# Recurrent gates one token group later, and the sigmoid's table loaded ahead of a wait

**Profiler page.** How to read it: one execution, slowest core, us unless ns; L and a number is a source line. 1 busy time by engine, 2 the same in 40 slices (tenths; PEclk the granted TensorE clock), 3 DMA queues, 4 the chain that set the end, 5 groups by cost and what they waited for, 6 DMA issues and landing times.

```text
span 1472.7 us, 25199 instructions
## 1 busy us (share of the span) xinstructions
PE 1365.7 (93%) x11028; PEld 591.2 (40%) x11028; DVE 670.5 (46%) x1235; ACT 278.1 (19%) x466; POOL 123.5 (8%) x76
## 2 busy tenths in 40 slices
PE   4899999979949999999999999999999999999992
PEld 3687776647823333333333333333333333333330
DVE  4546654442554353544535345353452534335344
ACT  5323454221510111011110101101010110101012
POOL 1222421211000000000000000000000000000000
PEclk9899999999959999999999999999999999999996
DMA  9521121676589999999999999999999999999984
GB/s 351 182 90 57 57 72 33 225 278 235 192 320 402 413 396 412 395 397 413 397 412 397 396 412 392 414 393 395 412 393 411 391 406 395 393 413 387 409 342 152
DMA packets 124275, 479.82 MB, mean 326 GB/s; under 512 B 11534, under 2 KB 13834, under 8 KB 107788
## 3 DMA queue, kind: packets, MB, share of 16 engines
q1 hardware_dynamic: 115234, 458.79, 79.3%
q0 software_dynamic: 3072, 10.49, 3.0%
q10 hardware_dynamic: 5866, 8.99, 2.0%
HBM read 464.59 MB, written 13.64 MB: 325 GB/s over the span
## 4 chain that ended last, share of the span: by engine, by line
PE 75%; DMA 10%; issue 6%; DVE 5%; ACT 2%; POOL 1%; SPq 0%; ACTq 0%; POOLq 0%; DVEq 0%
PE bank L1132 27%; PE bank L1137 14%; PE bank L1149 14%; PE bank L1154 7%; DMA late<-in_exp_up 3%; PE bank L369 3%; PE bank L371 3%; PE bank L370 3%; DMA raw<-in_w_out 2%; DMA arena<-in_exp_up 2%; DMA raw<-in_exp_up 2%; DMA raw<-in_ada_w 1%; PE bank L837 1%; PE bank L784 1%; PE bank L924 1%
## 5 line engine op out<-in xcount | busy, mean ns | idle before, releaser
L1132 PE MATMUL bank<-late,xs_t 128*32 128x512 f32 x1040 | 248.2, 594 | 7.2 <-DMA late<-in_exp_up 7.1
L1134 PE MATMUL bank<-late,xs_t 128*32 128x512 f32 x1040 | 246.0, 594 | 0.0
L1636 DVE SCALAR_TENSOR_TENSOR arena<-bank,gate,arena 64x512 f32<-64x512 f32 x64 | 73.3, 1145 | 288.0 <-ACT arena L726 286.0
L1588 DVE STREAM_TRANSPOSE arena<-arena 32x256 f32<-32x256 f32 x372 | 161.8, 435 | 71.9 <-PE bank L1154 66.1
L726 ACT ACTIVATE arena<-bank 64x512 f32<-64x512 f32 x64 | 37.7, 588 | 781.8 <-PE bank L1137 781.0
L1149 PE MATMUL bank<-late,arena 128*32 128x512 f32 x1280 | 153.0, 592 | 0.0
L1137 PE MATMUL bank<-late,xs_t 128*16 128x512 f32 x1040 | 137.8, 596 | 0.0
L1132 PEld LDWEIGHTS bank<-late,xs_t 128*32 128x32 f32 x1040 | 68.4, 110 | 161.3 <-issue 161.2
L1588 DVE STREAM_TRANSPOSE xs_t<-arena 32x256 f32<-32x256 f32 x192 | 83.5, 435 | 104.9 <-DMA arena<-xn_rows,slot_tok 102.1
L1132 PE MATMUL bank<-raw,xs_t 128*32 128x512 f32 x512 | 123.5, 599 | 3.1 <-DMA raw<-in_exp_up 2.2
L1134 PE MATMUL bank<-raw,xs_t 128*32 128x512 f32 x512 | 122.4, 600 | 0.0
(11 more groups left out here) (257 smaller groups left out, 1739.5 us busy)
## 6 DMA issues: line engine op xcount, KB each, us to landing
late<-in_exp_down SPq DMA_DIRECT2D x82, 1024.0 KB, 19.7
late<-in_exp_gate SPq DMA_DIRECT2D x65, 1024.0 KB, 21.2
late<-in_exp_up SPq DMA_DIRECT2D x65, 1024.0 KB, 21.2
raw<-in_exp_gate SPq DMA_DIRECT2D x32, 1024.0 KB, 20.1
raw<-in_exp_up SPq DMA_DIRECT2D x32, 1024.0 KB, 19.1
arena<-in_exp_gate SPq DMA_DIRECT2D x31, 1024.0 KB, 20.7
arena<-in_exp_up SPq DMA_DIRECT2D x31, 1024.0 KB, 20.7
raw<-in_ada_w SPq DMA_DIRECT2D x24, 1024.0 KB, 8.5
```

The costliest lines, as they stand in the source:

```text
L1132: mm(psum[banks[b]][32 * i:32 * i + 32, :], lat[i], g[:, j, c], start=first, stop=final)
L1134: mm(psum[banks[b]][64 + 32 * i:96 + 32 * i, :], lat[i], u[:, j, c], start=first, stop=final)
L1588: last = nc.vector.transpose(dst[:, :, 0:32], src[s0:s0 + 32, :].rearrange("p (k f) -> p k f", k=KT)[:, :, q:q + 32])
L1636: stt(hid_out(0, CAP_L, b), rows4(psum[banks[b]][64:128, :]), gate[64:128, p:p + 1], rows4(sgl[64:128, b, :]), ALU.mult, ALU.mult)
```

**Starting point.**

| What | Value |
|---|---|
| Median of 3 runs | 1478.9 us (1472.89 to 1480.43) |
| Span of the profiled execution | 1472.7 us |
| TensorE matmul busy | 1365.7 us, 93% |
| VectorE busy | 670.5 us, 46% |
| ScalarE busy | 278.1 us, 19% |
| GpSimd busy | 123.5 us, 8% |
| Gates' products (two groups of 32 matmuls) | first at 107.3 us, last at 229.3 us |
| Idle TensorE ahead of them, ended by the sigmoids | 11.2 us, 4 times (matmul and weight load counted) |
| Table loads of the sigmoid | 4, of 1283 ns each |

**Computes.**

```python
def _rglru_dir(x, wa, ba, wi, bi, lam, h0, reverse):
    xh = xf.reshape(bsz, n, LRU_HEADS, LRU_HEAD_DIM)
    r = jax.nn.sigmoid(jnp.einsum('bnhi,hij->bnhj', xh, wa.astype(jnp.float32)).reshape(bsz, n, w)
                       + ba.astype(jnp.float32))
    gi = jax.nn.sigmoid(jnp.einsum('bnhi,hij->bnhj', xh, wi.astype(jnp.float32)).reshape(bsz, n, w)
                        + bi.astype(jnp.float32))
    log_a = -LRU_C * r * jax.nn.softplus(-lam.astype(jnp.float32))
    a = jnp.exp(log_a)
    u = jnp.sqrt(-jnp.expm1(2.0 * log_a)) * gi * xf
...
    _, h = lax.associative_scan(_lin_combine, (a, u), reverse=reverse, axis=1)

def _mixer(h, lp, lru_h0, ret_s0, latent):
    proj = h @ lp['w_in']
    xl, yl, q, k, v, g = jnp.split(proj, IN_SPLITS, axis=-1)
    xl = _dwconv_centred(xl, lp['conv_w'], lp['conv_b'])
...
    out = jnp.concatenate([lru_out, ret_out], axis=-1) @ lp['w_out']
```

**Change tried.** The gates' step that stood behind group `u` stands behind group `u + 1` of the same half block, so the last step comes after the fifth group and the latent step 0 after the second. The transposes of the context (`turn_ctx`) stay behind the second group. On ScalarE a sigmoid of one column of the identity matrix, into a column of `sm` that nothing reads, stands ahead of the waits of each tile's first gates.

```diff
 S_FIN, S_MAX, S_SUM, S_REC, S_T, S_ST, S_O = 80, 88, 93, 98, 104, 112, 120
+S_IDLE = 126
 GATES_AT = {0: 0, 2: 1, 4: 2, 6: 3}
...
         def lru_gates_out(s):
             ct, ctxp, d = s // 4, s // 2 % 2, s % 2
+            if s % 4 == 0:
+                nc.scalar.activation(sm[:, S_IDLE:S_IDLE + 1], ident[:, 0:1], ACT.Sigmoid)
             act.wait_ge(gt_ps, s + 1)
             if s % 4 == 0:
                 if ct:
...
                 elif half:
                     last.then_inc(win_ps, 1)
-                if n - 4 in GATES_AT and u < 4:
-                    lru_gates(4 * GATES_AT[n - 4] + u)
+                if n - 4 in GATES_AT and u:
+                    lru_gates(4 * GATES_AT[n - 4] + u - 1)
                 if half == 0 and 1 <= bi <= 4 and u == 1:
                     turn_ctx(bi - 1)
```

**Forecast.** The half blocks form a loop through the scan's chain, without TensorE. Two loops growing about 1.3 us each, less 1.4 us gained in the first half block, sum to about +1 us: 1479.5 us, range 1473 to 1485.

**After the run.** Slower: a run takes 0.52% more time than it did.

The changed kernel is slower: 1484.29 us (median of 13 runs, 1479.89 to 1487.46) against 1478.39 us (13 runs, 1469.38 to 1481.98), a ratio of 1.0052 with a 95% interval of 1.0034 to 1.007. Ratios and intervals here are estimated from the single executions, so they aren't quotients of the medians (that quotient is 1.0040). The profiled execution has a span of 1482.4 us (1472.7 before).

What follows compares the result with a forecast made beforehand.

Steps and rivals of the forecast that it cites:

- the chain through the scan: From a tile's last sigmoids (161.94) through the scan to the next release (184.7): 22.8 us, without TensorE in it.
- the slow matmuls behind the wait: TensorE's slow matmuls behind the new wait on the second bank: 1.5 us added in each loop.
- TensorE would wait on the bank of the second group: TensorE reaches the group whose bank the rotary terms free about 4 us too early, at 177.5, and waits.
- the stalls that the change removes: TensorE's 2.60 us waits at the second latent pair in two half blocks, and one 2.25 us stall ahead of a context pair.
- What stands behind the wait: Four groups, two latent pairs, transposes, two context pairs and a sigmoid up to the last sigmoid: 16.6 us, against 16.7 before.
- each of the two loops grows by 1.3 us: Each half-block loop between last sigmoids gets about 1.3 us longer, from the new wait and slow matmuls.
- the first half block with gates gains 1.4 us: It gains 1.4 us: no 2.25 us stall, no slow group, one more group ahead of the last pair.
- the table load comes off a wait that no longer matters: ScalarE's 1.28 us sigmoid table load, moved early, leaves a wait that no longer matters.

**Why the prediction was wrong.**

The prediction gave 1479.5 us, range 1473 to 1485, and 0.86 for no change beyond 0.5%. The measured time of 1484.29 us lies inside that range, but the kernel is slower by 0.52%, with an interval (1.0034 to 1.007) that excludes no change. The ratio lies just past 0.5%, and since the interval also includes smaller changes, it isn't settled that the loss is over 0.5%. Two terms of the sum were wrong: the chain through the scan, held at a fixed length, and the slow matmuls behind the wait.

The main cause of the measured loss: the last context step of each tile stands behind the fifth group instead of the fourth. So 2.75 us of TensorE's work stand ahead of a tile's last sigmoids, and these start the chain (exponential, scan) whose end the next tile's gates need. Counted from the last sigmoids, TensorE is then one group further: it comes too early to a bank that VectorE frees only behind the scan, waits 6.16 us, and runs slow behind the wait (with fast scans this wait was 4.17 us, and 1.46 us with fast scans and the last step put back, so 2.7 us of it is the group and 2.0 us the slower scans; the rest comes with the first latent step, which had stood ahead of this bank's group). It also finishes the weights of the half block 2.75 us earlier, so ScalarE and GpSimd split the next weights earlier, and GpSimd's part falls onto the scan. With the last step alone put back behind the fourth group, and all else as changed, the wait was 1.46 us with the clock at 1.00 behind it, the scans were fast, the loop from tile to tile fell from 40.9 to 34.9 us, and the kernel took 1468.7 us (ratio to before 0.9931, interval 0.9909 to 0.9953).

Step by step:

- That TensorE would wait on the bank of the second group, in place of the stalls that the change removes: right. The wait is 6.16 us where 4 were computed; with the scans as fast as before it was 4.17.
- That the chain from the last sigmoids through exponential and scan takes the same 19.8 us to the rotary term (and 22.8 to the release of the next gates) as before the change: wrong, and the largest miss. It takes 21.8 us (123.87 to 145.64), since GpSimd's split of the next weights starts at 138.91, beside the scans, instead of at 143.06, and two scans take 1.42 and 2.21 us instead of 0.40 and 1.26. With GpSimd held until the rotary term behind the scan was done these two were 0.40 and 1.26 us again, the wait fell to 4.17 us, and the kernel took 1478.7 us (ratio 1.0028, 1.0009 to 1.0047). The prediction held the chain fixed because TensorE isn't in it; TensorE does set when GpSimd works beside it. The Trainium skill (SBUF — State Buffer, Who interferes with whom) says that a VectorE instruction with two inputs in SBUF contends with a GpSimd instruction that reads SBUF, that the port pair they share is an exclusive lock, and that issue order decides who is blocked. The trace agrees: the 128-element scan ends at 141.07, 0.28 us behind the end of GpSimd's split at 140.79, and the next 512-element scan ends at 143.20, 1.08 us behind the end of GpSimd's next instruction at 142.12; and the split, which began 0.46 us into the first scan, took 1.88 us itself instead of 1.29.
- The slow matmuls behind the new wait, sized at 1.5 us: too small. The group there takes 5.25 us instead of 2.75, so 2.5 us, with the granted clock at 0.50 to 0.52 for 5.3 us. The 1.5 came from the stalls of the kernel before; the slow matmuls behind its stall of 2.60 us did cost 1.7 us. Two waits of 4.17 us in one execution cost an estimated 1.6 and 3.0 us, so what sets this time stays open.
- What stands behind the wait, 16.6 us of groups, products and a sigmoid: right. Without the slow clock's 2.5 us, the 19.2 us that were measured leave 16.7. Moving the first latent step alone back ahead of the wait took 1.8 and 2.4 us off the two loops and brought the kernel to 1479.1 us (ratio 1.0016, 1.0001 to 1.0032).
- That each of the two loops grows by 1.3 us: wrong, as a sum of the two terms above. Each grew by 4.3 us (2.0 for the scan, 2.3 behind the rotary term, where the slow matmuls stand). Twice the 3.0 us between them is the 6 us between the forecast of +1 us and the 7.2 us at the first mask, near the measured 5.9 us between the medians.
- That the first half block with gates gains 1.4 us: right (1.41 us).
- That the table load comes off a wait that no longer matters: right for this change. With the shift alone and no early load the kernel took 1483.3 us (1.0050, 1.0029 to 1.007). But the early load alone, with the products where they were, gave 1470.5 us (0.9963, 0.9948 to 0.9977): each loop got 3.0 us shorter, 1.3 by the load and the rest because behind a stall of 1.3 us the granted clock stayed at 1.00. The Trainium skill (ScalarE: Activation LUTs, What ACT_TABLE_LOAD costs) gives about 1283 ns for the load, and the rows here have 1.28 us; it adds about 1380 ns of drain to every switch. The rows here show no such drain: in the kernel before, the sigmoids begin at 186.08, 0.02 us behind the end of the load that starts at 184.78. So the load took 1.3 us out of the wait, and the measurement decides.

What stays open: in the profiled executions the difference grows from 7.2 us at the first mask to 12.2 us where the output projection is done, through several waits on weights, and is 9.7 us at the end. Of this growth 2.1 us is TensorE's clock at the start of the output projection: behind a wait of 1.76 us it stood at 1.00 before and at 0.50 in the changed kernel, where it was at 0.50 already during the wait. Single executions of the kernel before spread over 12.6 us, so the other microseconds aren't explained here. Open is also whether the other three steps, one group later, would help without the early table load.

**What to carry to other kernels.**

Before moving work on an engine that seems to have idle time, find the loop that sets the pace (here sigmoids, scan, freed bank, products, sigmoids) and ask on which side of its wait each piece lands: ahead of it work was free here as long as the wait lasted, behind it all of it counted, and filler in front of the instruction that starts the chain counted too. A chain without the moved engine isn't fixed by that: see what the engine's earlier finish sets off on others that share something with it. A change of two parts is two changes; here one part alone made the kernel 0.4% faster and the other hid it.

**What the runs showed of the hardware.**

In the input projection TensorE's granted clock was 1.00 (2.4 GHz) ahead of stalls of 2.25 to 6.16 us and went down to 0.50 (the 1.2 GHz level) in or behind them. This cost 1.7 us on top of a stall of 2.60 us, 2.5 us on top of 6.16, and an estimated 1.6 and 3.0 us on top of two stalls of 4.17 us (from the wait to the last sigmoids 17.6 and 19.0 us passed, against 18.5 us for the same instructions behind the stall of 6.16). Behind stalls of 1.31 and 1.46 us it stayed at 1.00, so shortening a stall from 2.6 to 1.3 us brought 3.0 us. How long it stays low differs with nothing changed: behind two waits of 4.17 us in one execution the second window after the wait had 0.86 once and 0.50 once, and the loops were 38.1 and 39.4 us.

A scan of 128 elements took 1.42 us instead of 0.40 when it started 0.7 us into an instruction of GpSimd that had 1.1 us to go, and one of 512 elements 2.21 us instead of 1.26 beside one that had 1.1 us to go as well. So both lost about 1.0 us: the loss goes by what GpSimd still has to do, not by the size of the scan.
